# Weaving every projection row and every cache page between the column granules of a decoder layer on eight cores

## Chip, cores and metric

One Trainium2 chip, one program on all 8 cores. The time is the device time of the slowest core in microseconds (us). Each core has TensorE (matmuls), VectorE (DVE), ScalarE (ACT), GpSimd (POOL), a sync engine that issues the weight loads (SP), and 16 DMA engines.

## What is computed

One decode step of one layer, D_MODEL 2048, for a prompt of 256 tokens and 8 samples of 8 tokens each with 2048 keys of past in pages of 128. All of it in float32.

```
h = rms_norm(x, norm_mix_pre)
hq, hf, hi, hgate, dq, dk, dv, g_hg, g_da = split(h @ w_in)          # 7 x 1024 and 2 x 2048 columns
o_hg, s_new = hgrn2_recurrence(hq, hf, hi, lb, s0)                    # gated linear recurrence, 8 heads
y_hg = (rms_norm(o_hg, hg_norm_w) * silu(hgate)) @ w_branch_hg
o_da = diff_attend(dq, past and new keys, past and new values, T5 bias, lam)   # 16 softmax maps, 8 heads
y_da = (rms_norm(o_da, da_subln_w) * (1 - lam_init)) @ w_branch_da
x = x + rms_norm((sigmoid(g_hg) * y_hg + sigmoid(g_da) * y_da) @ w_out, norm_mix_post)
h = rms_norm(x, norm_ffn_pre)
x = x + rms_norm((silu(gate) * up) @ w_ffn_down, norm_ffn_post)       # gate, up = split(h @ w_ffn_up)
```

Outputs are x, the new keys and values, and the recurrent states of prompt and samples.

## The kernel before

Every core owns 32 prompt tokens and one sample (8 tokens), 40 rows in all, and does all heads for them. For keys, forget gates, values and inputs of the recurrence it needs all 256 prompt tokens, so those four projections are made on every core for 264 tokens, in halves: the column sets K0, K1, F0, F1, V0, V1, I0, I1 of 8 granules each. The other parts of w_in are needed for the 40 own rows alone: the row sets dq, hq, hgate, ghg0, ghg1, gda0, gda1 of 16 granules each. A granule is 128 x 1024 floats, 512 KB, one load.

Up to the end of these sets, the mixer, the matmuls run on split operands: ScalarE makes w_hi from a landed granule (line 503), DVE makes w_lo as the difference (line 756), each into one of 4 buffers, and TensorE multiplies (line 1113 for a column granule, 24 matmuls of 264 columns; line 1118 for a row granule, 4 matmuls of 512 columns). Behind the mixer come the branches (hg0, hg1, da0, da1), out0, out1, up0 to up10, down1 and down0, multiplied straight from the landed float32 granules (line 1128) and loaded in pairs of 1 MB.

One list, STREAM, holds all granules and the 16 key pages and 16 value pages of the core's sample in the order in which TensorE takes them. SP issues the weights of it in order; POOL issues the pages, gathers by the page table (line 484), and small tables, stores and the state. Each item gets a slot of a ring. Before an item is loaded, the one that had the slot must be done with (slot_free, lines 418 and 420 for SP): for a mixer granule when DVE has split it, else when TensorE has used it. The ring has RING = 12 slots. It grows by 6 when the columns are done with (WIDE, where x was), by 8 when the split buffers are free (2 * BUFS), by 8 when the mixer's tensors are dead and the states are stored (EXTRA), to 34.

WOVEN says how many row granules follow each column granule; KEY_PAGES puts the key pages behind columns of F1, V0 and I0. In before six row sets are woven; gda1 comes after I1 with the value pages between and behind its granules. The small work (norms, own scores, softmax, decays of the recurrence, transposes of stages to token order, states) is placed by hand: run_to(name, q) lets TensorE go on in STREAM up to that granule, split.upto(n) does the same for the splits on ScalarE and DVE. A set of columns is finished by scaled_cols (line 780), and TensorE starts the next only then. Key page products are at line 1144, value page products at line 1159, both 16 matmuls a page.

Of the kernel before, what the change touches and what calls it, by code (L numbers as in the profile page):

```python
# [24 lines left out]
P = 128  # L25
# [30 lines left out]
CONSTS = 12 * 16  # L56
# [8 lines left out]
        "I1": 8, "gda0": 16, "gda1": 16, "hg0": 8, "hg1": 8, "da0": 8, "da1": 8, "out0": 16, "out1": 16}  # L65
# [5 lines left out]
WOVEN = {"K0": (0, 0, 0, 0, 1, 1, 1, 4), "K1": (1, 2, 2, 2, 2, 0, 1, 4), "F0": (1, 1, 1, 1, 1, 1, 1, 4), "F1": (0, 1, 2, 1, 1, 1, 1, 4),  # L71
         "V0": (1, 1, 1, 1, 1, 2, 1, 4), "V1": (1, 1, 1, 1, 1, 1, 1, 2), "I0": (1, 2, 2, 2, 2, 2, 1, 4), "I1": (1, 2, 2, 2, 2, 2, 2, 3)}
# [3 lines left out]
def granules(name, a=0, b=None):  # L76
# [16 lines left out]

for _n, _granule in enumerate(granules("gda1")):
    STREAM.append(_granule)
    if _n >= 4:
        STREAM.append(("v", "V", _n - 4))
STREAM += [("v", "V", _i) for _i in range(SETS["gda1"] - 4, PAGES)]
for _name in list(SETS)[list(SETS).index("hg0"):]:
    STREAM += granules(_name)  # L100
# [53 lines left out]
def build(nc, w_stream, xT, x_pair, ck, cv, st, pt, g_pre, g_rows, hgw, lbl, lamv, table, c_ident, c_hot, c_pair,  # L154
          c_pick_s, c_pick_p, c_map, c_part, c_past, c_causal, c_rows, y, k_T, v_T, h_p, h_s):
    with ExitStack() as ctx:  # L156
# [120 lines left out]
        a_T = s_all[0:ROWS, KEYS - 512:KEYS]  # L277
        s_own = bias_p
# [813 lines left out]
        def _(pe):  # L1092
# [478 lines left out]
```

## Time and profile before

| | |
|---|---|
| median of 3 runs | 896.66 us (896.2 to 897.72) |
| profiled execution | 902.9 us, span of the slowest core 901.1 us (cores 894.4 to 901.1) |
| PE, DVE, ACT, POOL busy | 697.6, 307.4, 258.9, 66.8 us |
| DMA | 289.20 MB, mean 321 GB/s; q1 (SP's loads) 89.4%, q0 (POOL's) 7.9% of 16 engines' span |
| mean granted TensorE clock | 0.976 to 0.984 of full speed |
| loads | 178 of 512 KB, 10.6 us from issue to landing; 163 pairs of 1 MB, 33.7 us |

The DMA share is the mean busy share of the core's 16 DMA engines. An engine's busy time counts its instructions alone; waiting is not in it. Matmuls are pipelined, so the start of one to the start of the next says more of their pace than the duration of one. Times in us count from the start of the span.

### The profile page before, as it was taken

To read this page: it belongs to the slowest core of one execution; us is meant where nothing else is said; L and a number is where in the kernel's file an instruction comes from. 1 tells how busy PE (TensorE), PEld (TensorE's weight loads), DVE (VectorE), ACT (ScalarE), POOL (GpSimd) and SP (SyncE) were. 2 spreads that over 40 slices of the span, in tenths; PEclk is the share of its full clock that TensorE was granted. 3 is DMA by queue.
4 is the path that set the end of the run, shared out by engine and by line. 5 is a ranking of instruction groups with operands and counts; after the bars stand their busy time and mean duration, and the time that the engine had idled before them with its cause. 6 is when DMAs were issued, how large, how long until landed. Compare 5 with 4: busy or idle time off the path is not lost.

```text
span 901.1 us, 10472 instructions; the slowest of 8 cores (894.4 to 901.1 us)
## 1 busy us (share of the span) xinstructions
PE 697.6 (77%) x4284; PEld 401.4 (45%) x4284; DVE 307.4 (34%) x401; ACT 258.9 (29%) x340; POOL 66.8 (7%) x77
## 2 busy tenths in 40 slices
PE   5788899999999999868766866665667665666665
PEld 5768688888988887522212211111111111111111
DVE  5875877788777877411001000000000000000001
ACT  5764656555566677310001100000000000000000
POOL 0304001310020032300000000000000000000000
PEclk9899999999999999969998999999999999999999
DMA  8999999999989999999999999999999999999995
GB/s 247 273 337 281 333 305 296 310 333 321 336 277 314 337 306 330 297 343 330 332 339 339 343 328 339 340 334 331 343 341 331 335 343 339 333 339 340 339 332 193
DMA packets 57336, 289.20 MB, mean 321 GB/s; under 512 B 7489, under 2 KB 7585, under 8 KB 36422
## 3 DMA queue, kind: packets, MB, share of 16 engines
q1 hardware_dynamic: 50168, 266.76, 89.4%
q0 software_dynamic: 7120, 21.77, 7.9%
q8 instruction: 34, 0.56, 0.2%
q14 instruction: 14, 0.11, 0.0%
HBM read 285.91 MB, written 2.57 MB: 320 GB/s over the span
## 4 chain that ended last, share of the span: by engine, by line
DMA 53%; PE 1%; issue 0%; SPq 0%; ACT 0%; DVE 0%; DVEq 0%
DMA raw<-w_stream 51%; DMA h_s<-s 2%; PE ps L1128 1%; SPq L418 0%; DVE mixed L1088 0%; ACT junk L526 0%; DVEq L156 0%; PE ps L1404 0%; ACT small L749 0%; DVE small L1085 0%; SPq L330 0%; SPq L336 0%
## 5 line engine op out<-in xcount | busy, mean ns | idle before, releaser
L1128 PE MATMUL ps<-raw,in_b 128*64 128x512 f32 x832 | 205.2, 623 | 93.9 <-DMA raw<-w_stream 92.3
L756 DVE TENSOR_TENSOR w_lo<-raw,w_hi 128x1024 fp32r<-128x1024 f32 x176 | 209.1, 1221 | 86.2 <-ACT w_hi L503 85.5
L503 ACT ACTIVATE w_hi<-raw 128x1024 fp32r<-128x1024 f32 x176 | 179.1, 1053 | 119.6 <-PE ps L1113 87.7
L1128 PEld LDWEIGHTS ps<-raw,in_b 128*64 128x64 f32 x832 | 54.7, 140 | 233.6 <-DMA raw<-w_stream 142.0
L1113 PE MATMUL ps<-x_hi,w_hi 128*128 128x264 f32 x512 | 134.5, 297 | 16.9 <-ACT w_hi L503 15.8
L1113 PE MATMUL ps<-x_lo,w_hi 128*128 128x264 f32 x512 | 131.1, 290 | 0.0
L1128 PE MATMUL ps<-raw,hid 128*64 128x512 f32 x352 | 85.0, 603 | 49.9 <-DMA raw<-w_stream 49.5
L1113 PEld LDWEIGHTS ps<-x_hi,w_hi 128*128 128x128 f32 x512 | 99.1, 194 | 24.6 <-ACT w_hi L503 17.6
L1113 PEld LDWEIGHTS ps<-x_lo,w_hi 128*128 128x128 f32 x512 | 99.5, 194 | 1.2
L1074 DVE SCALAR_TENSOR_TENSOR gu<-ps,small,sig 104x256 f32<-104x256 f32 x11 | 5.3, 484 | 259.3 <-ACT sig L739 259.3
L1118 PE MATMUL ps<-w_lo,pack_a 128*104 128x512 f32 x224 | 70.8, 397 | 5.5 <-DVE w_lo L756 5.4
L1113 PE MATMUL ps<-x_hi,w_lo 128*128 128x264 f32 x512 | 74.2, 288 | 0.0
L1118 PE MATMUL ps<-w_hi,pack_a 128*104 128x512 f32 x224 | 72.0, 402 | 1.5 <-DVE lo_t L774 1.3
L1128 PEld LDWEIGHTS ps<-raw,hid 128*64 128x64 f32 x352 | 23.4, 136 | 110.8 <-issue 66.4
L1113 PEld LDWEIGHTS ps<-x_hi,w_lo 128*128 128x128 f32 x512 | 68.2, 193 | 0.0
L739 ACT ACTIVATE sig<-ps,small 104x256 f32<-104x256 f32 x11 | 5.2, 476 | 191.0 <-PE ps L1128 191.0
L526 ACT ACTIVATE junk<-ps 128x128 f32<-128x128 f32 (+1 forms) x12 | 4.5, 382 | 168.1 <-PE ps L1128 147.2
L1082 DVE TENSOR_TENSOR x1w<-ps,w_rows 104x512 f32<-104x512 f32 x2 | 1.4, 692 | 133.8 <-ACT junk L526 133.8
L1118 PEld LDWEIGHTS ps<-w_lo,pack_a 128*104 128x104 f32 x224 | 37.0, 168 | 22.3 <-DVE w_lo L756 9.0
L1128 PE MATMUL ps<-raw,in_a 128*64 128x512 f32 x128 | 31.0, 605 | 14.8 <-DMA raw<-w_stream 14.8
L1118 PEld LDWEIGHTS ps<-w_hi,pack_a 128*104 128x104 f32 x224 | 33.8, 169 | 10.1 <-ACT w_hi L503 2.2
L484 POOL DMA_INDIRECT raw<-cv,page_at x16 | 22.1, 1378 | 80.7 <-DVE w_lo L756 59.8
(260 smaller groups left out, 366.5 us busy)
## 6 DMA issues: line engine op xcount, KB each, us to landing
raw<-w_stream SPq DMA_DIRECT2D x163, 1024.0 KB, 33.7
raw<-w_stream SPq DMA_DIRECT2D x178, 512.0 KB, 10.6
x_raw<-xT SPq DMA_DIRECT2D x3, 528.0 KB, 13.0
bias_rows<-bias_vec POOLq DMA_DIRECT2D x1, 848.0 KB, 11.7
x_raw<-xT SPq DMA_DIRECT2D x2, 264.0 KB, 6.7
s<-st POOLq DMA_DIRECT2D x1, 512.0 KB, 17.7
h_p<-s_in POOLq DMA_DIRECT2D x1, 512.0 KB, 10.9
h_s<-s POOLq DMA_DIRECT2D x1, 512.0 KB, 14.4
```

Source lines behind the costliest of these rows:

```text
L484: pool.indirect_dma_start(raw[SLOT[i]][:, :], None, ck if item[0] == "k" else cv, bass.IndirectOffsetOnAxis(ap=page_at[:, item[2]:item[2] ...
L503: act.activation(w_hi[n % BUFS][:, :], slot[:, :], ACT.Copy).then_inc(hi_ready, 1)
L526: return act.activation(dst, src, ACT.Square, accum_out=to)
L739: act.activation(sig[0:PACK, :], ps[0:PACK, ROW_BANK[f"up{s}"], 0:256], ACT.Sigmoid, scale=small2[0:PACK, 3:4]).then_inc(sem("up_sig"), 1)
L756: dve.tensor_tensor(w_lo[n % BUFS][:, :], raw[SLOT[PLACE[WEIGHTS[n]]]][:, :], w_hi[n % BUFS][:, :].bitcast(F32), ALU.subtract).then_inc(lo ...
L1074: chain(dve.scalar_tensor_tensor(gu[0:PACK, :], bank[:, 0:256], small2[0:PACK, 4:5], sig[0:PACK, :], ALU.mult, ALU.mult))
L1082: done(dve.tensor_tensor(x1w[0:PACK, cols], ps[0:PACK, ROW_BANK[name], :], w_rows[0:PACK, 2, cols], ALU.mult), "ffn_out")
L1113: mm = pe.matmul(ps[:, m, 0:T], w[:, c, m, :], x[:, 2 * q + c, :], start=first, stop=last)
L1118: mm = pe.matmul(ps[0:PACK, 4 + b, :], pack_a[:, q, :], w[:, 512 * b:512 * b + 512], start=q == 0 and w is hi_w, stop=q == SETS[name] - 1 ...
L1128: mm = pe.matmul(ps[LO_AT * b:LO_AT * b + WIDE_X, ROW_BANK[name], :], x[:, k0 + q, :], slot[:, 512 * b:512 * b + 512], start=q == 0, stop= ...
```

## The change

All seven row sets are woven between the columns, the key pages begin in K1 and the value pages in V1 and end in I1, so STREAM is through with w_in and the cache when I1 ends. Four value pages are used together, into a bank that is emptied into a sum by DVE. The ring grows by 2 within I1, by 14 at the end of the mixer, by 6 later, to 34 as before. The da branch goes ahead of the hg branch. The small work moves with its data: the softmax of the sample from I1 and gda0 to V0, scores of the recurrence to I0, past keys to I0 and I1, the prompt's own values into I1; the bias matmul to K0, and the load of the state behind value page 4.

```diff
-WOVEN = {"K0": (0, 0, 0, 0, 1, 1, 1, 4), "K1": (1, 2, 2, 2, 2, 0, 1, 4), "F0": (1, 1, 1, 1, 1, 1, 1, 4), "F1": (0, 1, 2, 1, 1, 1, 1, 4),
-         "V0": (1, 1, 1, 1, 1, 2, 1, 4), "V1": (1, 1, 1, 1, 1, 1, 1, 2), "I0": (1, 2, 2, 2, 2, 2, 1, 4), "I1": (1, 2, 2, 2, 2, 2, 2, 3)}
+WOVEN = {"K0": (0, 0, 0, 0, 1, 2, 3, 4), "K1": (1, 1, 2, 2, 2, 2, 2, 2), "F0": (2, 2, 2, 2, 2, 2, 1, 1), "F1": (2, 2, 2, 2, 2, 2, 1, 1),
+         "V0": (1, 2, 2, 2, 2, 2, 2, 2), "V1": (2, 2, 2, 2, 2, 2, 2, 1), "I0": (2, 2, 2, 2, 2, 2, 2, 1), "I1": (2, 2, 2, 3, 2, 2, 2, 0)}
...
-KEY_PAGES = {(name, q): 4 * n + q % 4 for n, (name, first) in enumerate((("F1", 4), ("V0", 0), ("V0", 4), ("I0", 4)))
-             for q in range(first, first + 4)}
+PAGES_AFTER = {"K1": {6: 2}, "F0": {0: 2, 6: 2}, "F1": {0: 2, 2: 2, 4: 2, 6: 2}, "V0": {0: 2}, "V1": {3: 4, 7: 4}, "I0": {4: 4}, "I1": {1: 4}}
...
-_rows = [g for name in ("dq", "hq", "hgate", "ghg0", "ghg1", "gda0") for g in granules(name)]
+_rows = [g for name in ("dq", "hq", "hgate", "ghg0", "ghg1", "gda0", "gda1") for g in granules(name)]
+_pages = [("k", "K", n) for n in range(PAGES)] + [("v", "V", n) for n in range(PAGES)]
...
-RING, WIDE, BUFS, EXTRA = 12, 6, 4, 8
-STAGES = {PLACE["w", "I1", 7] + RING + 0: WIDE, PLACE["w", "hg0", 0] + RING + WIDE + 0: 2 * BUFS,
-          PLACE["w", "hg1", 4] + RING + WIDE + 2 * BUFS + 0: EXTRA}
+RING, FEW, WIDE, BUFS, EXTRA = 12, 2, 6, 4, 6
+SPLIT = NUMBER["w", "da0", 0]
+STAGES = {PLACE["w", "I1", 1] + RING: FEW, SPLIT + len(PAGE_ITEMS) + RING + FEW: WIDE + 2 * BUFS,
+          PLACE["w", "hg1", 0] + RING + FEW + WIDE + 2 * BUFS: EXTRA}
...
-        COLUMNS_LEFT = (("granule_used", end_of("I1")), ("kv_stored", 48))
+        FEW_LEFT = (("past_turned", 4), ("decays", 2))
...
+                    if item == ("k", "K", 8):
+                        pool.wait_ge(sem("K_out"), 2)
+                        pool.dma_start(k_T, K_T[:, :, 0:ROWS]).then_inc(sem("kv_stored"), 16)
+                    if item == ("v", "V", 5):
+                        small_load(s0[:, :, :], st, "state_landed")
+                    if item in (("v", "V", 2), ("v", "V", 9)):
+                        s = (2, 9).index(item[2])
+                        pool.wait_ge(sem("stage_set"), s + 1)
+                        pool.dma_start(v_T[s], stage[:, :, 0:ROWS]).then_inc(sem("kv_stored"), 16)
...
             def value_page(c):
-                slot = has_landed(pe, ("v", "V", c))
-                if c == 0:
-                    pe.wait_ge(sem("smp_pTc"), 2)
+                if c % 4 < 3:
+                    return
+                pages = range(c - 3, c + 1)
+                slots = [has_landed(pe, ("v", "V", n)) for n in pages]
+                for event, n in (((("smp_pTc", 2),), (("o_added", 1),), (("o_added", 2),), (("o_added", 3), ("past_kept", 4)))[c // 4]):
+                    pe.wait_ge(sem(event), n)
...
+                if c < PAGES - 1:
+                    pe.wait_ge(page_used, PAGES + c + 1)
+                    pe.sem_inc(sem("o_part"), 1)
...
+            def added(n):
+                dve.wait_ge(sem("o_part"), n + 1)
+                if n:
+                    dve.wait_ge(sem("o_added"), n)
+                    done(dve.tensor_tensor(o_sum[:, :], ps[:, 7, 0:2 * DV], o_sum[:, :], ALU.add), "o_added")
...
+            run_to("V1", 0)
+            pe.wait_ge(sem("own_pTc"), 1)
+            pe.wait_ge(sem("smp_pick"), 1)
+            for c in range(PAGES):
+                ins = pe.matmul(ps[:, 6 + c // 8, c % 8 * 64:c % 8 * 64 + 64], s_all[:, c * PAGE:c * PAGE + PAGE], pick_sr[:, :],
+                                start=True, stop=True)
+            done(ins, "smp_pT")
```

Behind I1 TensorE now turns od and the last stage, then goes into da0 with the states and the output of the recurrence at da0 3, da0 6, da1 2 and da1 5.

## Rows read from the trace of the kernel before

**Rows 1.** Page, the chain that ended last, by line, share of the span.
```profile
DMA raw<-w_stream 51%; DMA h_s<-s 2%; PE ps L1128 1%; SPq L418 0%; DVE mixed L1088 0%; ACT junk L526 0%; DVEq L156 0%; PE ps L1404 0%; ACT small L749 0%; DVE small L1085 0%; SPq L330 0%; SPq L336 0%
```

**Rows 2.** Stretches of core 5, the slowest, then one of core 4.
```profile
core 5: us, PE busy (x) PEld busy (x) DVE busy (x) ACT busy (x) POOL busy (x), PEclk, DMA share, GB/s
0.00:95.00 95.00, 75.03 (x479) 65.33 (x479) 65.47 (x83) 56.59 (x78) 19.48 (x37) 0.96 0.98 289
120.00:165.00 45.00, 44.95 (x349) 39.36 (x348) 33.45 (x39) 27.96 (x35) 6.58 (x5) 1.00 0.94 293
165.00:210.00 45.00, 44.49 (x408) 37.05 (x407) 36.35 (x49) 25.43 (x27) 8.04 (x7) 1.00 1.00 330
210.00:250.00 40.00, 39.67 (x299) 35.72 (x299) 32.06 (x45) 23.60 (x28) 0.80 (x1) 1.00 1.00 331
250.00:275.00 25.00, 24.91 (x172) 22.20 (x171) 18.92 (x18) 17.09 (x20) 6.19 (x5) 1.00 0.87 269
275.00:315.00 40.00, 39.67 (x329) 34.22 (x328) 31.52 (x29) 26.20 (x28) 0.00 (x0) 1.00 1.00 332
315.00:345.00 30.00, 29.45 (x198) 25.11 (x197) 22.27 (x25) 22.86 (x26) 7.63 (x6) 1.00 0.99 312
90.00:375.00 285.00, 279.73 (x2287) 236.37 (x2289) 215.19 (x255) 178.51 (x209) 42.17 (x34) 0.99 0.97 315
450.00:870.00 420.00, 273.07 (x1116) 74.73 (x1116) 15.31 (x32) 19.10 (x40) 0.00 (x0) 0.98 1.00 337
...
120.00:165.00 45.00, 44.95 (x353) 39.71 (x352) 33.06 (x39) 28.09 (x34) 8.26 (x7) 1.00 0.96 302
```

**Rows 3.** Waits of SP's queue, 95 to 375 us: us, times, longest.
```profile
SPq L420 <- DVE w_lo L756: 159.7, 99, 5.8
...
SPq L338 <- PE ps L1159: 23.1, 4, 13.6
```

**Rows 4.** Timeline of PE: start us, us, engine, line, what; two rows each kind.
```profile
14.74 0.29 PE L1113 MATMUL ps<-x_hi,w_hi 128*128 128x264 f32 x1
...
17.70 0.28 PE L1113 MATMUL ps<-x_hi,w_hi 128*128 128x264 f32 x1
...
38.10 0.63 PE L1118 MATMUL ps<-w_hi,pack_a 128*104 128x512 f32 x2
...
39.03 0.60 PE L1206 MATMUL ps<-x_sum,ones 128*128 128x264 f32 x2
...
352.76 0.65 PE L1159 MATMUL ps<-raw,s_all 128*32 128x128 f32 x16
...
353.34 0.71 PE L1118 MATMUL ps<-w_hi,pack_a 128*104 128x512 f32 x2
```

**Rows 5.** Timeline of PE around the woven stretch's start and end and behind.
```profile
97.84 0.72 PE L1118 MATMUL ps<-w_lo,pack_a 128*104 128x512 f32 x2 [2.13 <-DVE w_lo L756]
...
335.70 3.68 PE L1295 MATMUL ps<-pick_sr,s_all 128*128 128x64 f32 x32
...
339.55 1.09 PE L1283 MATMUL ps<-ident,f_T 128*128 128x128 f32 x8
...
349.75 0.31 PE L1317 MATMUL ps<-qg_own,k_grown 128*40 128x64 f32 x2
...
351.45 0.28 PE L1317 MATMUL ps<-qg_smp,k_grown 128*40 128x64 f32 x2
...
367.45 0.42 PE L1348 MATMUL ps<-v_tokA,bias_p 40*32 40x128 f32 x8
...
368.98 0.41 PE L1348 MATMUL ps<-v_tokC,bias_p 96*32 96x128 f32 x8
```

**Rows 6.** Groups by form on DVE, 0 to 420 us: busy, mean ns, idle before.
```profile
L756 DVE TENSOR_TENSOR w_lo<-raw,w_hi 128x1024 fp32r<-128x1024 f32 x176 | 209.1, 1221 | 86.2 <-ACT w_hi L503 85.5
```

**Rows 7.** DMA issues: median us to landing.
```profile
raw<-cv,page_at POOLq DMA_INDIRECT x16, 10.3
```

**Rows 8.** Waits of SP's queue over the whole span.
```profile
SPq L330 <- DMA h_s<-s: 8.4, 1, 8.4
```

More of the change, by code:

```diff
@@ L89 @@
         STREAM += [("w", _name, _q)] + _rows[:_n]
-        if (_name, _q) in KEY_PAGES:
-            STREAM.append(("k", "K", KEY_PAGES[_name, _q]))
         del _rows[:_n]
[L94 to L99, printed above, removed]
+        _n = PAGES_AFTER.get(_name, {}).get(_q, 0)
+        STREAM += _pages[:_n]
+        del _pages[:_n]
+for _name in list(SETS)[list(SETS).index("da0"):]:
     STREAM += granules(_name)
@@ L582, in _ @@
             split.upto(at("F0", 1) + 3)
+            act.wait_ge(sem("bias_landed"), 16 * 16)
+            kept_scores(0)
+            split.upto(at("F0", 2) + 3)
             act.wait_ge(sem("bounds_d"), 1)
@@ L858, in _ @@
             done(dve.tensor_reduce(lam_s[:, 0:2], lam_p[:, :, :], AX_X, ALU.add), "bounds_d")
-            done(dve.tensor_scalar(page_at[:, :], pages[:, :], float(PAGE), part[:, :], ALU.mult, ALU.add), "page_at")
             split.upto(at("F0", 2) + 3)
@@ L898, in decays, with products @@
                 chain(ins)
-                split.upto(n + 2)
+            def products(s):
                 for h in range(4 * s, 4 * s + 4):
@@ new lines, in _ @@
+            keys(0)
+            queries(0)
+            split.upto(at("V0", 3) + 3)
+            dve.wait_ge(sem("s_kept"), 4)
+            dve.tensor_tensor(s_all[:, KEYS - PAGE:KEYS], ps[:, SCORE_BANKS[3], 384:512], near[:, 0:PAGE], ALU.add)
+            dve.wait_ge(sem("s_new"), 1)
+            done(dve.tensor_tensor(s_all[:, KEYS + OWN:S_LEN], ps[:, 7, 0:NQ], near[:, PAGE:NEAR], ALU.add), "s_near")
+            split.upto(at("V0", 4) + 3)
+            dve.wait_ge(sem("s_near"), 1)
+            chain(dve.tensor_reduce(small[:, 16:17], s_all[:, :], AX_X, ALU.max))
@@ new lines, in _ @@
+            done(dve.tensor_scalar(small[:, 17:18], small[:, 16:17], -1.0, None, ALU.mult), "smp_max")
+            split.upto(at("V0", 5) + 3)
+            past_decays(1)
+            split.upto(at("V0", 6) + 3)
+            products(1)
+            split.upto(end_of("ghg0") + 3)
+            add_rows(sg_hg[0:ROWS, :], 0, 4, 4, "gate_out")
+            dve.wait_ge(sem("smp_p"), 1)
+            chain(dve.reciprocal(small[:, 19:20], small[:, 18:19]))
+            chain(dve.tensor_scalar(small[:, 19:20], small[:, 19:20], coef[:, 0:1], None, ALU.mult))
@@ L931, in _, with stage_free @@
+            done(dve.tensor_scalar(pick_sr[:, :], pick_s[:, :], small[:, 19:20], None, ALU.mult), "smp_pick")
+            def stage_free(name):
+                dve.wait_ge(sem("turned"), turn(name))
             split.upto(end_of("V0") + 3)
             scaled_cols(stage[:, :, :], "V0", "stage_set")
-            decays(1, end_of("V0") + 5)
-            def stage_free(name):
-                dve.wait_ge(sem("turned"), turn(name))
+            split.upto(at("V1", 0) + 3)
+            dve.wait_ge(sem("smp_pT"), 1)
@@ new lines, in _ @@
+            dve.wait_ge(sem("da_root"), 1)
+            chain(dve.reciprocal(small[:, 32:36], small[:, 32:36]))
+            chain(dve.tensor_scalar(small[:, 32:36], small[:, 32:36], 1.0 - LAM_INIT, None, ALU.mult))
+            for n in range(4):
+                ins = dve.scalar_tensor_tensor(od[:, n, :], o_at[n], small[:, 32 + n:33 + n], gain_o[:, 1, :], ALU.mult, ALU.mult)
+            done(ins, "od")
+            split.upto(SPLIT)
+            add_rows(sg_da[LO_AT:PACK, :], 1, 4, 7, "gate_out")
@@ L1236, in _ @@
             turn_rows(lo_t, 7, HEADS, "hq_T")
[L1238 to L1239 removed]
+            run_to("V0", 2)
             pe.wait_ge(sem("s_kept"), 3)
[L1241 to L1247 removed]
+            for g in range(2):
+                for j in range(4):
+                    h = 4 * g + j
+                    ins = pe.matmul(ps[32 * j:32 * j + 32, 7, 0:NQ], q_smp[:, h, :], K_T[:, h, OWN:ROWS], start=g == 0, stop=g == 1)
+            done(ins, "s_new")
+            run_to("V0", 5)
+            pe.wait_ge(sem("s_near"), 1)
             pe.wait_ge(sem("own_pick"), 1)
```

613 lines of the change are left out of this document (305 added, 308 removed).

## The prediction, made before the change was run

> **What bounds the kernel now.** I read the chain that ended last, then the stages, then who waits for whom, then the duration of one item on each engine. The chain is transfers: 51% of the span is weights on their way, the next entry 2%, TensorE's matmuls 1% [rows 1]. So the end is set by when the last weight lands, and the question is where the transfers fall behind. The stage table says it. From 450 us on the core moves 337 GB/s at a busy share of 1.00; from 90 to 375 us, the mixer, it moves 315 GB/s, and the loss isn't even: 330, 331 and 332 GB/s in three stretches, but 293 from 120 to 165 us, 269 from 250 to 275, and 312 from 315 to 345 [rows 2]. There TensorE is busy all the time (44.95 of 45 us, 24.91 of 25) and the DMA share falls to 0.94 and 0.87. The sync queue shows why: for 159.7 us of the mixer it waits for the DVE split that frees a slot, and 23.1 us for value pages [rows 3]. With 12 slots a load can start only when the item 12 places earlier has been consumed, so where TensorE needs longer per item than DMA, the ring sets the rate.
>
> Does that hold in numbers? Three durations of TensorE: a column granule 17.70 - 14.74 = 2.96 us, a row granule 39.03 - 38.10 = 0.93 us, a page 0.58 us as near as the next row lets me say [rows 4]. A granule or page is 0.524 MB, which at 331 GB/s takes DMA 1.58 us. So a column granule costs TensorE 1.4 us more than it costs DMA, a row granule gives 0.65 back, a page 1.0. One column with two rows is 4.82 on TensorE against 4.75 on DMA: even. With one row it is 3.89 against 3.17: TensorE-bound. The poor stretches follow F0 and F1 (11 row granules to 8 columns each) and V1 (9 rows, no page); the good one at 275 to 315 lies in I0 and I1 (16 rows each).
>
> **The sum for before.** F0's first row granules run at 97.84 us, the last row granule woven into I1 ends at 335.70 [rows 5]: 237.9 us. In it 48 columns x 2.96 = 142.1, 75 rows x 0.93 = 69.8, 16 key pages x 0.58 = 9.3, together 221.2; 16.7 us are small products, transposes and gaps. DMA by 95 us has moved 95 x 289 GB/s = 27.5 MB [rows 2]; 5.4 MB of that are x and small tables by their sizes (an estimate), so some 42 granules. When place 176 is consumed DMA may be at 188: (188 - 42) x 1.58 = 231 us and 1 us of stores, so 327 us. TensorE is there at 336, 9 us late. The stage table has the same by another way: a share of 0.97 over 285 us is 8.6 us of idle queues, a rate of 315 in place of 331 is 285 x (1 - 315/331) = 13.8 us [rows 2].
>
> **The change, part by part.** (1) The order. All 112 row granules and all 32 pages now lie between the columns: F0 and F1 have 14 rows each, V0 to I1 15, with 4, 8, 2, 8, 4 and 4 pages. Nothing is computed more or less; bytes are equal. TensorE then runs, from place 37 (where it stands at 97.8 us; it is fed as it lands there, five places behind): 49 x 2.96 = 145.0, 90 x 0.93 = 83.7, 32 x 0.58 = 18.6, the same 16.7, and what moves in from behind I1: turning the sample's probabilities 3.7, one more turn of past keys 1.1, the scores of the recurrence 2.0 (349.75 to 351.45 and the last one's 0.28), the prompt's values 1.9 (367.45 to 368.98 and 0.41) [rows 5]. Sum 272.7: I1 ends at some 371 us. The ring there has 14 slots, so DMA may be at place 222: (222 - 43) x 1.58 = 283 and 2.6 for the state load and stores, 95 + 286 = 381 us. DMA is now the later one, by 10 us. Halfway the slack is smaller: at the end of F0 TensorE is at 147 (9 columns, 16 rows, 6 pages, 4 us of small work), DMA with 12 slots ahead at 154, slack 7; at V0's start 189 against 202; at I0's 281 against 292. So the ring no longer bounds anywhere, and DMA should keep 331 GB/s. That gives back between 8.6 us (idle share alone) and 13.8 us (the rate). I take the middle, 11.2.
>
> (2) DVE. Its split takes 1.22 us a granule [rows 6]. V0 is the fullest set: 23 granules 28.1 us; and about 14 us of scans, the maximum over 2088 keys, decays, keys and sums of rows, by the mean durations of these forms. 42 us against 40.4 on TensorE and 39.6 on DMA: 2 us late, in a place with 13 us of slack, and V1 gives it back (23 granules and some 9 us of small work, 37 against 49). Cost nothing; with the slack gone it would cost its 2 us. ScalarE is less busy than VectorE in every stretch [rows 2], and its exponential over the same keys moves along: the same answer.
>
> (3) Value pages now wait for the fourth and are used in one go, with one more wait for TensorE's own end and a VectorE addition per group. Four of 12 slots are held until then. A page lands 10.3 us after its issue [rows 7]; between the freeing of the fourth page's slot and its use TensorE has three columns and six rows, 3 x 4.82 = 14.5 us; so it is there in time by 4 us, less what four issues in a row take. I take 0.3 us a group, 1.2 in all. Bounds: 0, and 4 x 5 us of TensorE standing, of which the slack of 7 to 13 us hides all but some 7 to 13.
>
> (4) GpSimd's order. The bias tables start earlier (its matmul before K0's sixth granule), the state load moves behind value page 4, the stores of k and v in front of key page 8 and value pages 2 and 9. Two of these wait for a stage that DVE fills at the end of V0 and of V1, with pages behind them. Page V2 is used four columns after that (19 us and 3.7 of turning), issue to landing is 10.3: hidden, worth 0. If the cover were gone TensorE would wait about 10 us once.
>
> (5) The tail. The da branch goes first, the states later; slots 28 to 33 need the states stored. Before, the sync queue waits 8.4 us for that store [rows 8] and no transfer is lost. After, from 371 us TensorE has 16 us of such work and 13 paired granules, so states at some 410 to 415 and landed 14 us later (the store's time), 429; place 260 is due at 442. Hidden by 13 us; without it each us is one of the end. From 450 us on nothing changes, and the tail behind the last transfer neither.
>
> Sum: 11.2 - 1.2 = 10.0 us. The profiled execution is 902.9 us with a span of 901.1; the median of the three runs, 896.66, lies 6.2 below it. The gain is the same in either: 892.9, or **886.7** against the median.
>
> **A rule against the change.** Core 4 falls to 302 GB/s in the same stretch in which core 5 falls to 293 [rows 2], so the cores lose together and none takes up what the other leaves. The Trainium skill (HBM Reference, Specifications (TRN2)) says that the two cores of a pair share one memory domain, with about 358 GB/s each when both stream and more for one alone. By that rule a core's gap is the neighbour's gain and filling it in both brings less; as an estimate by its 358 the mixer could also gain 34 us. No row here comes to 358 over a long stretch.
>
> **Rivals.**
> A, the forecast: gain 7 to 12.5 us, 884 to 890. Chance 0.42.
> B, TensorE stays late in part: small gaps on its path (PE waits for q_out, smp_pick, each stage) add up beyond the 7 us of slack at F0 or the 10 at I1, and DMA idles in short pieces. For: 16.7 us of small work and gaps are already in before. Half of the idle stays: gain 2 to 7, 890 to 895. Chance 0.22.
> C, the whole rate comes back, and up to the 337 GB/s of the later part: 13.8 to 285 x (1 - 315/337) = 18.6, less 1.2: gain 12.6 to 17.4, 879 to 884. For: the later part shows the rate. Against: its loads bring 8 KB to a partition, the mixer's 4 KB, and 332 was the best here. Chance 0.12.
> D, memory itself bounds the mixer, the gaps being paid by slower packets: the change moves them only. For: 312 GB/s at a share of 0.99 from 315 to 345. Against: 331 held over 165 to 250. Gain under 1.8: 896.7. Chance 0.10.
> E, slower: the groups of four value pages. If their landing is late (issues queue behind the stores, and each is due only when the item 12 before it is split), TensorE stands at V1's middle and end, in I0 and I1, while four slots are held. It decides from the point where the four waits sum to more than slack, gain and margin: 10 + 10 + 1.8 = 22 us, 5.5 us each. At 7 us each it loses 28 - 20 = 8 us: 905. For: in before value pages have the longest landing of the pages, and the sync queue's longest wait is on them. Against: the 4 us in hand above. Chance 0.14, which takes in small losses.
>
> **How the numbers follow.** Likeliest is A, 886.7, its own range 884 to 890. The range takes in B, A, C: 880 to 896; left out are most of D and E, about 0.2. Faster by over 0.2% (1.8 us, about what the runs can tell from no change): A, B, C, 0.76. Within: D, 0.10. Slower: E, 0.14.
>
> **What the new profile must show.** The mixer at 325 GB/s or more in each stretch, with no stretch below 310; the sync queue's waits for the DVE split shorter in sum; TensorE waiting for landed weights in the mixer again, as it hardly does now; I1's end near 371 us and DMA by then at place 218 or more; the share 1.00 from 90 us on. It is wrong if TensorE waits for pages at the value groups, if DMA's share stays at 0.97, or if the share is 1.00 and the rate still 315 (then D).

## The result, and the profile after

In twelve executions of each on one chip the changed kernel took 898.05 us (median, 896.35 to 899.64) and the kernel before 896.99 (895.13 to 898.84): ratio 1.0019, 95% interval 1.001 to 1.0027. Twice more, on other chips, it stood at 1.0038 (1.0024 to 1.0052) and 1.0027 (1.0011 to 1.0042). So it is 0.2 to 0.4% slower, not 1.1% faster. In some executions of any of these kernels the cores of one die are granted a lower clock and take longer: the ratios leave out those that stand clearly apart, but milder ones are still in some of them, and by the medians without these the first edit of the first series stands at about 1.003 in place of 1.0058, the last edit of the fourth at about 0.999 in place of 1.0005.

The profiled execution took 897.81 us with a span of 896.0. The one of the kernel before was 6 us above its own median, so the two spans aren't compared; waits and places within them are, and rates with one reserve: behind 480 us the two profiles run at 337 and 341 GB/s. First the chain by line, then stretches of core 6, the slowest, and the value pages' loads, as [rows 7].

```profile
DMA raw_near<-w_stream 26%; DMA raw_extra<-w_stream 11%; DMA raw_split<-w_stream 7%; DMA raw_wide<-w_stream 4%; PE ps L1169 1%; DMA g_halves<-g_rows 1%; PE ps L1484 0%; SPq L418 0%; DVE mixed L1129 0%; ACT junk L526 0%; DVEq L152 0%; POOL x_rows L492 0%; DMA h_s<-s 0%; PE ps L1469 0%; POOL to_rows L493 0%
```

```profile
core 6: us, PE busy (x) PEld busy (x) DVE busy (x) ACT busy (x) POOL busy (x), PEclk, DMA share, GB/s
0.00:95.00 95.00, 76.77 (x496) 67.13 (x497) 69.35 (x92) 57.69 (x80) 24.09 (x40) 0.95 0.98 301
120.00:165.00 45.00, 44.40 (x390) 37.01 (x389) 35.20 (x42) 27.69 (x34) 9.57 (x9) 1.00 0.99 328
165.00:210.00 45.00, 40.57 (x343) 35.27 (x343) 33.29 (x47) 23.97 (x26) 4.85 (x4) 0.92 0.98 325
210.00:250.00 40.00, 35.54 (x234) 31.64 (x233) 30.09 (x44) 23.04 (x26) 3.65 (x4) 0.91 0.82 263
250.00:275.00 25.00, 24.82 (x223) 21.85 (x222) 20.57 (x26) 16.72 (x18) 4.50 (x5) 1.00 0.88 263
275.00:315.00 40.00, 35.93 (x296) 31.59 (x295) 25.93 (x24) 24.62 (x26) 8.62 (x8) 1.00 1.00 324
315.00:345.00 30.00, 29.41 (x271) 26.08 (x271) 20.67 (x19) 17.46 (x19) 5.36 (x4) 1.00 0.99 337
90.00:375.00 285.00, 267.15 (x2223) 232.27 (x2223) 205.61 (x235) 169.16 (x186) 39.39 (x33) 0.97 0.96 313
450.00:870.00 420.00, 280.86 (x1166) 78.45 (x1164) 15.31 (x32) 18.10 (x40) 0.00 (x0) 0.99 1.00 341
```

```profile
raw_near<-cv,page_at POOLq DMA_INDIRECT x16, 13.7
```

The chain is as before, transfers. The holes of before are filled: 120 to 165 us runs at 328 GB/s (293 in [rows 2]), 315 to 345 at 337 (312). In their place stands a deeper one: 210 to 275 us at 263. The mixer as a whole is where it was, 313 GB/s against 315. But now TensorE isn't busy in it: 267.15 of 285 us against 279.73. Who does it wait for? The waits of TensorE, 90 to 380 us, in the changed kernel (us, times, longest):

```profile
PE ps L1159 <- DVE sg_hg L779: 7.3, 2, 4.5
PE ps L1154 <- DVE K_T L785: 3.3, 1, 3.3
PE ps L1154 <- DVE f_T L785: 2.3, 2, 1.9
PE ps L1159 <- DVE hgu L943: 2.2, 1, 2.2
PE ps L1209 <- DMA raw_near<-cv,page_at: 0.9, 1, 0.9
```

and in a second profile of the kernel before, taken on another chip:

```profile
PE ps L1118 <- DVE w_lo L756: 2.6, 2, 2.0
PE ps L1113 <- PE ps L1144: 1.2, 4, 0.3
```

(`w_lo` is what DVE's split writes, `w_hi` what ScalarE's writes.) All waits of TensorE from 90 to 375 us, added up, are 5.1 and 4.5 us in the two profiles of before and 17.9, 18.7 and 19.7 in the three of the changed kernel. The new ones over 1 us are the ends of sets: K_T is the end of K1 and f_T of F0 and F1 (column sets, emptied by scaled_cols), hgu the end of hgate and sg_hg of ghg0 and ghg1 (row sets). TensorE may start the next set only when DVE has emptied the bank. The largest is the one at 237 us. TensorE's timeline there (start us, duration us, engine, line, what, and idle time ahead of it):

```profile
229.98 0.28 PE L1154 MATMUL ps<-x_hi,w_hi 128*128 128x264 f32 x1
...
232.37 0.61 PE L1159 MATMUL ps<-w_lo,pack_a 128*104 128x512 f32 x2
237.44 1.18 PE L1159 MATMUL ps<-w_hi,pack_a 128*104 128x512 f32 x2 [4.46 <-DVE sg_hg L779]
...
239.28 0.42 PE L1154 MATMUL ps<-x_hi,w_hi 128*128 128x264 f32 x1
...
244.12 0.62 PE L1159 MATMUL ps<-w_hi,pack_a 128*104 128x512 f32 x2
```

and DVE's:

```profile
233.10 0.61 DVE L916 TENSOR_TENSOR_SCAN past_cum<-f_T,nothing 128x224 f32<-128x224 f32 x1
233.90 2.36 DVE L761 TENSOR_TENSOR w_lo<-raw_near,w_hi 128x1024 fp32r<-128x1024 f32 x2 [0.20 <-ACT w_hi L503]
236.18 1.21 DVE L779 TENSOR_TENSOR sg_hg<-ps,lo_t 40x1024 f32<-40x1024 f32 x1
```

Row granule 15 of ghg0 and 0 of ghg1 lie behind one column granule, next to each other. TensorE is through with ghg0 at 232.98. DVE does scans, splits two granules further on (its list says: up to three behind the set's end), and only then takes the sum. TensorE has nothing else it may do, 4.46 us. At other ends the split that DVE takes first is of a granule that has only just landed. At hgate's end ScalarE waits 1.76 us for a granule that comes behind the one TensorE is to take next, DVE waits for ScalarE, and hgate's sum stands behind both:

```profile
177.21 1.06 ACT L503 ACTIVATE w_hi<-raw_near 128x1024 fp32r<-128x1024 f32 x1 [1.76 <-DMA raw_near<-w_stream]
178.30 1.23 DVE L761 TENSOR_TENSOR w_lo<-raw_near,w_hi 128x1024 fp32r<-128x1024 f32 x1 [1.59 <-ACT w_hi L503]
```

At K1's end it is the same, only that 0.7 of the 3.3 us would have been waited anyway: the `w_hi` of the next column granule was ready at 100.50 us, TensorE was through at 99.76 and went on at 103.10. When TensorE goes on at 237.44 us, it goes on slowly: the row granule takes 1.84 us for 0.93, the column granule at 239.28 takes until 244.12, 4.84 us where one takes 2.96 [rows 4], with matmuls of 0.42 us for 0.28. The stretches of 5 us show the clock it was granted, and what that does to the transfers:

```profile
235.00:240.00 5.00, 2.56 (x8) 2.05 (x9) 4.06 (x7) 2.16 (x3) 0.00 (x0) 0.67 0.77 223
240.00:245.00 5.00, 5.00 (x26) 4.79 (x26) 1.91 (x2) 1.25 (x2) 0.94 (x1) 0.65 0.68 189
245.00:250.00 5.00, 5.00 (x41) 4.70 (x40) 3.14 (x4) 1.68 (x3) 2.71 (x3) 1.00 0.22 62
250.00:255.00 5.00, 5.00 (x34) 4.14 (x33) 3.28 (x5) 3.52 (x5) 1.71 (x2) 1.00 0.77 213
```

With 12 slots, what TensorE doesn't consume isn't loaded, a few us later: 62 GB/s from 245 to 250. The waits of SP's queue, 95 to 380 us, have their longest there (15.5 us, from 239.6 to 255.1), in front of it four value pages that POOL can issue only one by one as slots come free:

```profile
SPq L420 <- DVE w_lo L761: 154.4, 77, 15.5
```

By the stretches of 15 us, with bytes moved set against 337 GB/s, the core was behind by 9.9 us at 90, 16.2 at 240, 27.3 at 270 and 29.7 at 480 us; the core of before by 14.0, 22.8, 26.4 and 33.3. From 240 to 270 the changed kernel loses 11.1, that of before 3.6. From 90 to 480 us both lose the same by this measure, 19.8 and 19.3; but the profile of the changed kernel runs faster behind it:

```profile
90.00:480.00 390.00, 357.08 (x2719) 263.90 (x2717) 228.73 (x287) 187.06 (x225) 47.31 (x40) 0.97 0.98 320
480.00:870.00 390.00, 252.13 (x1034) 69.30 (x1032) 14.62 (x31) 17.38 (x37) 0.00 (x0) 0.98 1.00 337
```

```profile
90.00:480.00 390.00, 358.74 (x2738) 274.30 (x2737) 228.23 (x282) 187.41 (x224) 42.16 (x38) 0.96 0.97 320
480.00:870.00 390.00, 253.44 (x1050) 69.95 (x1048) 14.62 (x31) 16.06 (x36) 0.00 (x0) 0.99 1.00 341
```

Against each profile's own rate behind 480 us the kernel before (first pair) loses 390 x (1 - 320/337) = 20 us there and the changed one 390 x (1 - 320/341) = 24. The second profile of before gives 21, two more of the changed kernel 26 and 30. That is where its time goes; up to 90 us it is some 1 to 4 us ahead.

### The profile page after: what moved, and what is told of

It reads as the page before. It is cut to its first block, busy times and chain, and to the rows that moved or that the text cites. A ratio compares the mean times of both kernels' runs of the same rounds, so it can differ in the third digit from the quotient of the medians.

```text
span 896.0 us, 10492 instructions; the slowest of 8 cores (887.4 to 896.0 us)
## 1 busy us (share of the span) xinstructions
PE 698.7 (78%) x4284; PEld 411.7 (46%) x4284; DVE 310.6 (35%) x405; ACT 259.8 (29%) x340; POOL 65.1 (7%) x77
## 4 chain that ended last, share of the span: by engine, by line
DMA 49%; PE 2%; issue 2%; POOL 0%; ACT 0%; DVE 0%; SPq 0%; DVEq 0%
DMA raw_near<-w_stream 26%; DMA raw_extra<-w_stream 11%; DMA raw_split<-w_stream 7%; DMA raw_wide<-w_stream 4%; PE ps L1169 1%; DMA g_halves<-g_rows 1%; PE ps L1484 0%; SPq L418 0%; DVE mixed L1129 0%; ACT junk L526 0%; DVEq L152 0%; POOL x_rows L492 0%; DMA h_s<-s 0%; PE ps L1469 0%; POOL to_rows L493 0%
## 5 line engine op out<-in xcount | busy, mean ns | idle before, releaser
L761 DVE TENSOR_TENSOR w_lo<-raw_near,w_hi 128x1024 fp32r<-128x1024 f32 x174 | 207.8, 1222 | 89.9 <-ACT w_hi L503 89.2
L503 ACT ACTIVATE w_hi<-raw_near 128x1024 fp32r<-128x1024 f32 x174 | 178.4, 1053 | 133.9 <-PE ps L1154 85.2
L1154 PE MATMUL ps<-x_hi,w_hi 128*128 128x264 f32 x512 | 139.2, 304 | 19.9 <-ACT w_hi L503 13.3
L1154 PE MATMUL ps<-x_lo,w_hi 128*128 128x264 f32 x512 | 135.5, 297 | 0.0
L1169 PE MATMUL ps<-raw_near,in_b 128*64 128x512 f32 x312 | 77.5, 623 | 29.2 <-DMA raw_near<-w_stream 29.2
L1169 PE MATMUL ps<-raw_split,in_b 128*64 128x512 f32 x192 | 45.8, 602 | 20.9 <-DMA raw_split<-w_stream 19.2
L1169 PEld LDWEIGHTS ps<-raw_near,in_b 128*64 128x64 f32 x312 | 20.6, 140 | 80.8 <-DMA raw_near<-w_stream 45.5
L1159 PEld LDWEIGHTS ps<-w_lo,pack_a 128*104 128x104 f32 x224 | 38.2, 172 | 17.9 <-DVE w_lo L761 3.7
L1169 PE MATMUL ps<-raw_extra,in_b 128*64 128x512 f32 x120 | 29.1, 604 | 17.8 <-DMA raw_extra<-w_stream 17.8
L1169 PE MATMUL ps<-raw_near,hid 128*64 128x512 f32 x120 | 29.1, 603 | 16.9 <-DMA raw_near<-w_stream 16.9
L1169 PEld LDWEIGHTS ps<-raw_split,in_b 128*64 128x64 f32 x192 | 12.2, 136 | 51.6 <-DMA raw_split<-w_stream 31.1
```

Of the source, the lines that this page charges most:

```text
L503: act.activation(w_hi[n % BUFS][:, :], slot[:, :], ACT.Copy).then_inc(hi_ready, 1)
L761: dve.tensor_tensor(w_lo[n % BUFS][:, :], raw[SLOT[PLACE[WEIGHTS[n]]]][:, :], w_hi[n % BUFS][:, :].bitcast(F32), ALU.subtract).then_inc(lo ...
L1154: mm = pe.matmul(ps[:, m, 0:T], w[:, c, m, :], x[:, 2 * q + c, :], start=first, stop=last)
L1159: mm = pe.matmul(ps[0:PACK, 4 + b, :], pack_a[:, q, :], w[:, 512 * b:512 * b + 512], start=q == 0 and w is hi_w, stop=q == SETS[name] - 1 ...
L1169: mm = pe.matmul(ps[LO_AT * b:LO_AT * b + WIDE_X, ROW_BANK[name], :], x[:, k0 + q, :], slot[:, 512 * b:512 * b + 512], start=q == 0, stop= ...
```

## The experiments

Theories, as the expectations number them. **1**: the ends of row sets that fall between two adjacent row granules. **2**: small work bunched on ACT and DVE in V0 and V1. **3**: value pages that take the slots of pages used with them; **5** is its rival, that these slots cost whatever TensorE waits for. **4**: the ends of all sets, column sets above all. In before, four rows stand behind the last column granule of every column set but V1 (two) and I1 (three), some 3.7 us of other work for TensorE while DVE empties the bank; the change keeps K0's four and leaves K1 to I1 two, one, one, two, one, one and none. All ratios are to the kernel before on the same chip. There are five series on four chips, the second and third on one; before took 904.01, 898.59, 898.52, 904.25 and 894.91 us in them.

### First series: row ends and small work (before 904.01 us)

The kernel before once more, and three edits.

> The kernel before once more, with a profile on the same chip as the three that follow. The profiled execution of before was 902.9 us where the median of its runs is 897; if the 5 us by which the two traces differ are this chance alone, this profile shows about 340 GB/s from 450 to 870 us in place of 337, a span near 895, and still about 315 to 318 GB/s from 90 to 375 us with its gaps at 120 to 165 and 250 to 275. If they are real, the later part stays at 337.

It took 903.27 us, with 315 GB/s from 90 to 375 us and 338 from 450 to 870, so the picture of before holds, and its lower rate behind the mixer wasn't the chance of one execution.

```diff
-         "V0": (1, 2, 2, 2, 2, 2, 2, 2), "V1": (2, 2, 2, 2, 2, 2, 2, 1), 
+         "V0": (1, 2, 2, 2, 2, 2, 1, 3), "V1": (2, 2, 2, 2, 2, 2, 1, 2), 
```

> The changed kernel with two row counts shifted (V0 ends 2, 1, 3 and V1 ends 2, 1, 2), so that ghg1 and gda0 begin behind a column granule. Theory 1: TensorE's waits for DVE's sum of the row set before (4.5 and 2.8 us in the changed kernel, with the clock at half for some 10 us behind the first) are what puts it too late in V0, and the ring then starves DMA from 235 to 262 us by 11 us. It expects these waits below 1 us, the stretch 210 to 275 us at 300 GB/s or more in place of 263, and a time of 888 to 893. Theory 2 (the row of work bunched on ScalarE and DVE there, the exponential and the scans) expects the waits to move to another place and 896 to 898. Theory 3 (four slots held by value pages and the single file of their loads) expects the gap unchanged and 897 to 899.

Ratio 1.0058 (1.003 to 1.0086). The waits for sg_hg fell from 7.3 to 1.5 us, and one of 4.9 us for a value page came up: value page 4 has the slot of page 3, which is in use until all of the first group are. Sum of waits 18.8 us, as many as without the edit. From 210 to 275 us the rate rose from 263 to 291 GB/s, and the time didn't fall. Theory 1 has the wait right and the price wrong.

```diff
 ACT
-            split.upto(at("V0", 6) + 3)
             act.wait_ge(sem("smp_max"), 1)
 DVE
-            split.upto(at("V0", 6) + 3)
-            products(1)
             split.upto(end_of("ghg0") + 3)
...
+            products(1)
             split.upto(at("V1", 1) + 3)
```

> The changed kernel with the exponential of the sample's scores one column granule earlier on ScalarE and the scans of the second four heads moved from V0's seventh granule to V1's first on DVE; rows and pages stay. Theory 1 expects the wait for the row sum at ghg1 to shrink from 4.5 to some 2.5 us (the sum itself, 1.02 and 1.21 us, stays between two neighbouring row granules) and a gain of 2 to 4 us: 894 to 896. Theory 2 expects most of the loss back: 889 to 893. Theory 3 expects 897 to 899.

Ratio 1.0069 (1.0054 to 1.0083), seven runs: no gain. The longest wait for sg_hg is 2.7 us in its profile, near the 2.5 that theory 1 expected; its other waits aren't compared, as the clock granted in its mixer was 0.81. Both edits together:

> Both edits at once. Theories 1 and 2 both expect the gap from 235 to 262 us nearly closed (DMA share above 0.95 from 210 to 275) and 886 to 891; if both waits count, this is 2 to 4 us below the better of the two alone. Theory 3 expects 897 to 899.

1.0032 (1.0004 to 1.006), waits of 17.0 us, the longest now for the value page 4.0, K_T 3.9, hgu 3.6 and f_T 2.3. That speaks against theory 2: with the bunch dissolved nothing is won that lies outside the intervals. What is left are ends of sets that the edits didn't touch.

### Second series: column ends, look-ahead, value pages (before 898.59 us)

> The changed kernel once more, timed beside before on the chip of the next three. Its first 12 runs gave a ratio of 1.0019. All theories expect 1.000 to 1.004, its gap of 250 to 300 GB/s between 235 and 275 us, and TensorE's waits on DVE at the ends of K1, hgate, F1, ghg0 and ghg1.

1.0038 (1.0024 to 1.0052). The other three hold the two edits above, and one more each. Here, in place of the first of them, rows are dealt anew so that three or four stand behind the last column granule of K1 to I0 (two for V1), and row sets end in front of a column granule:

```diff
-"K1": (1, 1, 2, 2, 2, 2, 2, 2), "F0": (2, 2, 2, 2, 2, 2, 1, 1), "F1": (2, 2, 2, 2, 2, 2, 1, 1),
-"V0": (1, 2, 2, 2, 2, 2, 2, 2), "V1": (2, 2, 2, 2, 2, 2, 2, 1), "I0": (2, 2, 2, 2, 2, 2, 2, 1), "I1": (2, 2, 2, 3, 2, 2, 2, 0)}
+"K1": (1, 1, 2, 2, 2, 1, 1, 4), "F0": (2, 2, 2, 2, 1, 1, 1, 3), "F1": (2, 2, 2, 2, 2, 0, 1, 3),
+"V0": (1, 2, 2, 2, 2, 2, 1, 3), "V1": (2, 2, 2, 2, 2, 1, 2, 2), "I0": (2, 2, 2, 2, 2, 2, 2, 3), "I1": (2, 2, 2, 2, 2, 1, 2, 0)}
```

> The kernel with both edits of the third experiment, and the rows dealt out anew so that three or four row granules stand behind the last column of K1, F0, F1, V0 and I0, as in before, where the changed kernel has one or two. Theory 4 (end of a column set: TensorE cannot begin the next set until DVE has scaled the last one out of the four banks, and DVE first splits three more granules, which with short tails are columns of the next set that have not landed yet) expects the waits on K_T (3.9 us) and f_T (2.3) below 1 us, the clock at full speed behind them, TensorE 5 to 8 us earlier at V1, and a ratio 0.005 to 0.01 under that of the third experiment, that is 0.993 to 0.998. Theory 5 (DMA bounds the stretch to 200 us anyway, and only the value pages' slots cost) expects no change: 1.001 to 1.005.

0.9942 (0.9924 to 0.9961), six runs: the first kernel faster than before. The wait for K_T is gone, f_T 0.6; 318 GB/s from 90 to 375 us.

```diff
 before scaled_cols of K1, F0, F1, V0 and the frees of V1, I0
-            split.upto(end_of(set) + 3)
+            split.upto(end_of(set) + n)      # n = 2, 1, 1, 2, 1, 1
```

> The third experiment's kernel with rows as they are, but DVE splits only the row granules of the tail (two, one, one, two, one, one) ahead of scaling K1, F0, F1, V0, V1 and I0, in place of three granules. Theory 4 expects the same waits to go and a ratio of 0.994 to 0.999; some of it is lost as DVE can't split ahead at these places. Theory 5 expects 1.001 to 1.005.

0.9985 (0.9968 to 1.0002). DVE empties the bank one or two splits earlier, the rows stay where the change has them: the wait for K_T is gone here too, f_T is at 1.0, and it is half the gain of the other way.

```diff
-"V1": {3: 4, 7: 4}, "I0": {4: 4}
+"V1": {3: 4}, "I0": {0: 4, 4: 4}
...
-            split.upto(at("I0", 0) + 3)
+            split.upto(at("I0", 1) + 3)
             added(1)
```

> The third experiment's kernel with the second group of value pages three items later, behind I0's first column, so that its first page no longer takes the slot of a page of the group before. Theory 5 expects TensorE's wait for a value page (4.0 us in the third experiment, 4.9 in the first) and the 9.4 us wait of the sync queue for that page's slot to go, DMA above 320 GB/s from 250 to 315 us, and a ratio of 0.994 to 0.999. Theory 4 expects the wait to go but the ratio to fall by 0.002 at most: 1.000 to 1.004.

0.9978 (0.9966 to 0.9989). With the ghg ends mended the value page's wait was 4.0 us; it is gone, and the ratio is 0.5% below that of the kernel without this edit. That one was timed on another chip, and the next series doesn't bear the 0.5% out.

### Third series: one edit at a time on the changed kernel (before 898.52 us)

The rows dealt anew, without anything else:

> The changed kernel with the rows dealt anew alone (three or four of them behind the last column granule of a set, and row sets that end in front of a column granule); the softmax exponentials and the scans stay where the change put them. Theory 4 (set ends): most of the gain of the tails kernel is here, ratio to before 0.994 to 0.998 against 1.002 to 1.004 of the changed kernel. Theory 2 (bunched work on ACT and DVE in V0 is what costs): no gain, 1.001 to 1.004. Profile: K_T wait gone, f_T wait under 1 us, sg_hg waits under 2 us.

0.9965 (0.995 to 0.998). The waits for K_T and hgu are gone, sg_hg is at 1.5 us, f_T at 0.6. The longest of TensorE's waits from 90 to 380 us:

```profile
PE ps L1209 <- DMA raw_near<-cv,page_at: 4.7, 1, 4.7
PE ps L1159 <- DVE lo_t L779: 3.0, 1, 3.0
PE ps L1159 <- DVE w_lo L761: 2.4, 2, 1.8
```

The row counts of WOVEN alone turn a loss of 0.4% into a gain of 0.35%, on one chip. The value pages' move without it:

> The changed kernel with value group 2 moved behind I0,0 alone. In its profile the wait for a value page was 0.9 us, since the waits for sg_hg of 7.3 us in all came ahead of it and covered the pages. Theory 3 (slots of value pages cost by TensorE's wait): nothing to gain while the other waits stand, ratio to before 1.001 to 1.004. Theory 5 (the slots cost by what SP and POOL can't issue meanwhile, whatever TensorE does): 0.5% less than the changed kernel, 0.996 to 0.999.

1.0039 (1.001 to 1.0068), waits of 20.3 us: nothing. Theory 5 falls. Both, and both with the exponentials and scans spread:

> Both: rows dealt anew and value group 2 behind I0,0, but exponentials and scans where the change put them. Theories 3 and 4: 0.991 to 0.995, that is 0.2 to 0.4% below the kernel with the rows alone. If the place of exponentials and scans matters (theory 2), it stands 0.2% or more above the kernel that has all three; if not, the two are the same within 0.15%.

> The tails kernel with value group 2 moved to four pages right behind I0,0, so that no value page takes the slot of one that is used with it. Theory 4 with theory 3 (column set ends and page slots both cost, and add up): the tails kernel stood at 0.9942 of before with a wait of 4.2 us for a value page; that wait goes and TensorE stays at full clock behind it, so the ratio is 0.990 to 0.993. Theory 4 alone (the page's wait was only slack): 0.994 as before. In its profile: no wait for cv pages over 1 us, 250 to 275 us at 300 GB/s or more, DMA deficit against 337 GB/s at 480 us under 27 us.

0.9955 (0.994 to 0.997) and 0.995 (0.9935 to 0.9965): the same, so theory 2 is out for good. The page's wait is gone in both. What that brings beside the rows alone, 0.1%, is within the intervals, and with the exponentials and scans spread it is nothing (0.995 with the move, 0.9942 without, in the second series). The 4.7 us went, but the sum of waits only from 14.0 to 13.0 us, as those for `w_lo` grew from 2.4 to 4.2 and those for `w_hi` from 0.4 to 2.0. So that a page's slot costs time where TensorE comes to it on time, theory 3, isn't shown.

### Fourth series: halves, the reverse, one wait more (before 904.25 us)

> The changed kernel with the rows of K1, F0 and F1 alone dealt anew; V0 to I1 as the change has them. Their waits in the changed kernel: K_T 3.3, f_T 1.9. If each set end costs by its own wait (theory 4, in parts that add up), this has half or more of the gain of all, 0.997 to 1.000 against 0.9965 for all and 1.0038 for none, and the sg_hg waits stay at 4.5 and 2.8 us. Rival (what counts is only the stretch from 235 to 262 us, where the memory lost 11 us): no gain, 1.002 to 1.004.

> The changed kernel with the rows of V0, V1, I0 and I1 alone dealt anew. Moving rows of V0 and V1 alone had given nothing (1.0058, with a wait of 4.9 us for a value page in place of the waits for sg_hg). Theory 4 in parts: some gain from I0's end, 1.000 to 1.003. Rival (the stretch 235 to 262 us is all): nearly the whole gain, 0.996 to 0.998. 210 to 275 us then at 310 GB/s or more.

1.0049 (1.0034 to 1.0065) and 1.0018 (1.0002 to 1.0034). Their longest waits, the early half first:

```profile
PE ps L1159 <- DVE sg_hg L779: 7.3, 2, 4.5
PE ps L1159 <- DVE lo_t L779: 3.8, 1, 3.8
...
PE ps L1209 <- DMA raw_near<-cv,page_at: 3.3, 1, 3.3
```

```profile
PE ps L1209 <- DMA raw_near<-cv,page_at: 5.2, 1, 5.2
PE ps L1159 <- DVE hgu L943: 4.0, 1, 4.0
PE ps L1154 <- DVE K_T L785: 3.1, 1, 3.1
PE ps L1154 <- DVE f_T L785: 1.6, 2, 1.1
```

Sums of 21.7 and 18.3 us: with the early ends mended, TensorE comes sooner to the late ones and waits there as long, and a value page is late besides. The early half lies above what was expected of it (0.997 to 1.000, or 1.002 to 1.004 by the rival); the late half lies in the 1.000 to 1.003 that theory 4 gave it, and its rival, the whole gain from 235 to 262 us, is refuted. Neither half holds the gain; the ends don't add up one by one. The changed kernel and the one with all rows dealt anew weren't timed on this chip, so how far the halves fall short of the whole is read across chips.

The reverse, in the kernel before:

```diff
-"K1": (1, 2, 2, 2, 2, 0, 1, 4), "F0": (1, 1, 1, 1, 1, 1, 1, 4), "F1": (0, 1, 2, 1, 1, 1, 1, 4), "V0": (1, 1, 1, 1, 1, 2, 1, 4), "I0": (1, 2, 2, 2, 2, 2, 1, 4)
+"K1": (1, 2, 2, 2, 2, 1, 2, 2), "F0": (1, 1, 1, 1, 2, 2, 2, 1), "F1": (0, 1, 2, 1, 2, 2, 2, 1), "V0": (1, 1, 1, 2, 2, 2, 2, 1), "I0": (1, 2, 2, 2, 2, 3, 3, 1)
```

> The reverse: the kernel before, its four rows behind the last column granule of K1, F0, F1, V0 and I0 cut to two, one, one, one and one, and dealt to the columns ahead. Nothing else. Theory 4: TensorE waits 2 to 4 us for K_T, f_T or stage at four or five set ends, at lower clock behind each, 8 to 15 us in all while TensorE is the bound there: ratio 1.006 to 1.015. Rival (the short ends only cost together with more rows and pages in the stretch): waits under 1 us each, 0.999 to 1.002.

1.0036 (1.0021 to 1.0052): slower by short ends alone, 3.3 us, by less than expected, with waits of 7.4 us for 4.5 and 5.1. TensorE waits at two ends, those of K1 and F0, not at five. The first is put down to `w_hi`, ready at 97.77 us after a late landing, but the emptying of K1 ended at 97.76, so it is both:

```profile
PE ps L1113 <- ACT w_hi L503: 3.5, 1, 3.5
PE ps L1113 <- DVE f_T L780: 2.0, 1, 2.0
```

```diff
-            split.upto(end_of("hq") + 3)        # ACT and DVE; the same for hgate
+            split.upto(end_of("hq") + 1)
```

> The kernel with rows dealt anew and value group 2 behind I0,0, and besides ACT and DVE take the sums of hq and hgate one granule behind the set's end, not three. Its model still had one wait of 3.0 us for lo_t at 131 us and a granted clock below 1 behind it (120 to 165 us at 311 GB/s). Theory 4 (a set's end costs where the work that frees it stands behind splits of granules that haven't landed): that wait falls under 1 us, 120 to 165 us at 325 GB/s or more, ratio 0.3 to 0.4% below that kernel's 0.9955: 0.991 to 0.993. If other waits take its place or the memory is the bound by now: 0.994 to 0.997.

1.0005 (0.998 to 1.0031) where 0.991 to 0.993 was expected. The wait for lo_t is gone, but not its price: all waits are 11.6 us where the kernel without this edit has 13.0, those for `w_hi` and `w_lo` are 6.9 where it has 6.2, and the mixer is at 318 GB/s for 320. That kernel wasn't timed on this chip, so what of the 0.5% is the edit and what is the chip stays open.

### Fifth series: both on one chip (before 894.91 us)

> The changed kernel once more, so that it stands beside the next kernel on one chip: 1.001 to 1.006 of before (it has stood at 1.0019 and 1.0038).

> The kernel with rows dealt anew and value group 2 behind I0,0 once more, on the same chip as the changed kernel. Theory 4: 0.6 to 1.0% below the changed kernel whatever the chip, and below the kernel before. Rival (its 0.9955 was that chip's alone, as the ratios of two half measures of 1.0049 and 1.0018 on another chip could be read): within 0.3% of the changed kernel.

The changed kernel took 897.04 us, 1.0027 (1.0011 to 1.0042), and with rows dealt anew and value group 2 behind I0,0 889.99 us (six runs), 0.9936 (0.9913 to 0.9958). That is 7.05 us or 0.8% below the changed kernel on the same chip, and faster than before. Its longest waits, and its mixer; then the mixer of the changed kernel beside it:

```profile
PE ps L1159 <- DVE w_lo L761: 3.6, 4, 1.8
PE ps L1159 <- DVE lo_t L779: 3.4, 1, 3.4
PE ps L1154 <- ACT w_hi L503: 2.7, 5, 1.1
```

```profile
90.00:375.00 285.00, 271.03 (x2299) 232.60 (x2298) 208.99 (x242) 176.34 (x198) 37.66 (x33) 0.99 0.98 320
```

```profile
90.00:375.00 285.00, 265.21 (x2202) 230.33 (x2202) 204.65 (x234) 169.24 (x185) 39.95 (x33) 0.96 0.94 308
```

Against 337 GB/s it loses 13.4 us from 90 to 480 us; the three profiles of the changed kernel lose 19.8, 23.3 and 24.0, the two of before 19.3 and 20.0. Against the 342 GB/s that both profiles of this chip reach behind 480 us, it is 19 us where the changed kernel has 30. Waits of TensorE are 13.7 us against 19.7.

## Why the prediction was wrong

**What bounds.** Right: the ring, paced by TensorE, holds back the transfers of the mixer, and the loss sits between 90 and 375 us. Part 1 is where it fails.

**(1) The order: the failed step.** The sum for TensorE took "the same 16.7" us for small work and gaps, and set the rest by counts. The counts were right: without waits and with the clock up, the stretch from 120 to 165 us ran at 328 GB/s. But gaps aren't a constant of the work; they belong to the order. Before had its four rows at each set's end, and they covered what DVE needs to empty a bank. The sum counted how many rows a set has and not where they lie in it. The waits grew from 5.1 us to 17.9, and behind four of the five long ones the clock fell, 0.99 to 0.97 in the mean of the stretch, about 6 us of 285 (an estimate). TensorE began F1 at 147.6 us, where 147 was reckoned for F0's end, V0 at 195.4 (189 reckoned), I0 at 297.3 (281), and was through with I1's last column at 386.6, not 371. Of the 10 us of slack at the end nothing was left. Rival B named this ("TensorE stays late in part: small gaps on its path"), expected half of the idle time to stay, and still a gain of 2 to 7 us. It took all of the gain.

Of the 11.2 us that were to come back, the kernels with rows dealt anew get 3 to 6 (0.35 to 0.64% of the whole time), with 13 to 14 us of waits still in. Whether the rest comes back when these go was not shown: the one kernel that took a further wait away wasn't faster, on another chip.

**(2) DVE in V0.** From V0's first split to V1's DVE took 51 us (189.9 to 240.7), not 42. But not by the amount of its work: spreading it changed nothing in the time. It is the order in its list, splits before sums, that TensorE waits for.

**(3) Value groups.** 1.2 us against 0.9, 1.4 and 1.8 measured as a wait in three profiles: near, and by luck. The page that shares a slot with one of the group before it wasn't seen; TensorE waits 3.3 to 5.2 us for it as soon as other waits ahead of it are taken away. The landing was 13.7 us, not 10.3. Rival E, these waits as the way to the slower side, is refuted: they moved away and the ratio stayed 1.0039.

**(4) GpSimd's order.** No wait on its stores appears among TensorE's. Between the value pages of the first group, issued at 242.16, 246.98, 249.79 and 252.78 us, it stores the stage, 0.83 us; the fourth page waits for a split in any case.

**(5) The tail.** Right: 341 GB/s from 450 us on, SP waits 2.3 us for the state's store. That it is 341 and not 337 isn't the change: on each of the two chips that have profiles of the kernel before, or of the one made from it, and of kernels made from the changed one, all of them run at 337 or 338 GB/s behind 480 us.

**Rivals C and D.** D is refuted, 328 and 337 GB/s were moved in stretches that had 293 and 312. Of C, the rate was there (337 at 315 to 345), for 30 us. As for the rule of the pair's shared domain in the Trainium skill (HBM Reference, Specifications (TRN2)): nothing here tests it, since all cores were held back alike (261 to 278 GB/s on the eight from 210 to 275 us), but the mixer's fair stretches and the part behind it, 324 to 341 GB/s, all lie below its 358.

## What to carry to other kernels

In a stream that several engines share in order, count not only how much each stage has of what, but what the bound engine has to do right behind each set's end while another empties its bank; dealing the rows so that three or four cheap items stand there was worth 0.7% here, and they look like waste in a table of counts. Waits in a row can cover each other: take one away and look for the next before judging it (the ends of K1 to F1, the ghg ends and the value page each gave nothing alone). And try the emptying of a bank in front of the splits of items that nobody needs yet: it gave half the gain for the column sets, and none was measured for hq and hgate.

## What was not expected of the hardware

A wait of TensorE can cost more than its length. Behind the one of 4.46 us the granted clock was 0.67 and 0.65 in two stretches of 5 us, with matmuls at 0.42 us for 0.28, and the row granule and the column granule behind it took 0.9 and 1.9 us more than at the full 2.4 GHz. It doesn't follow each wait: behind those of 3.34 (K_T), 2.19 (hgu) and 1.89 us (f_T) stretches of 5 us show 0.80, 0.71 and 0.66, but behind one of 2.80 us, the second for sg_hg, the clock stayed at 1.00:

```profile
180.97 0.71 PE L1159 MATMUL ps<-w_hi,pack_a 128*104 128x512 f32 x2 [2.19 <-DVE hgu L943]
...
289.07 0.71 PE L1159 MATMUL ps<-w_hi,pack_a 128*104 128x512 f32 x2 [2.80 <-DVE sg_hg L779]
```

What decides it no run here shows. The same kernel differs by chip: before took 894.91 to 904.25 us, so the ratios of different chips are compared with care, and the main one was repeated with both kernels beside each other on one chip.
